# Two rectified steps in flight and top-8 rounds dealt out later in the index stage of a hybrid decoder layer

## Time and profile before

| | |
|---|---|
| median of 3 runs | 785.89 us |
| the profiled execution: time / span | 786.7 us / 784.8 us |
| TensorE busy | 694.6 us (88%) |
| VectorE busy | 411.7 us (52%) |
| ScalarE busy | 287.3 us (37%) |
| chain that ended last | TensorE 51%, VectorE 14%, DMA 8%, ScalarE 6% |
| stretch 99 to 186 us (index steps): TensorE / VectorE / ScalarE busy | 77.69 / 71.84 / 38.55 us of 87 us |
| stretch 183 to 345 us (attention units): TensorE / VectorE / ScalarE busy | 154.95 / 122.24 / 101.70 us of 162 us |

### The profile page before, as it was taken

The page is one execution under the profiler, slowest core; times in us unless marked ns, Lnnn a source line. Parts: engine busy times, 40 slices in busy tenths (PEclk is TensorE's granted clock), DMA queues, the critical chain, the costliest instruction groups (busy, mean ns, idle before and its releaser), DMA issues.

```text
span 784.8 us, 9728 instructions
## 1 busy us (share of the span) xinstructions
PE 694.6 (88%) x3451; PEld 442.2 (56%) x3451; DVE 411.7 (52%) x876; ACT 287.3 (37%) x514; POOL 121.7 (16%) x148
## 2 busy tenths in 40 slices
PE   1799979998998999999999799989979979788873
PEld 0347747666776777777887678863333323333321
DVE  2386867998888667654312646563542211121118
ACT  5132255244447778632231225343122211121223
POOL 3055852310002022000000001010121121111100
PEclk9999999999999999999999899999989999999998
DMA  9989740402303030303354172699999999999972
GB/s 332 398 304 379 257 172 1 117 11 98 108 0 108 1 108 1 108 1 108 108 215 156 57 268 82 247 403 390 419 422 420 418 421 419 420 419 414 407 312 107
DMA packets 50300, 179.27 MB, mean 228 GB/s; under 512 B 9624, under 2 KB 13826, under 8 KB 36428
## 3 DMA queue, kind: packets, MB, share of 16 engines
q1 hardware_dynamic: 44308, 166.26, 54.3%
q0 software_dynamic: 4784, 8.19, 2.9%
q10 hardware_dynamic: 1160, 4.20, 1.4%
HBM read 174.13 MB, written 12.59 MB: 238 GB/s over the span
## 4 chain that ended last, share of the span: by engine, by line
PE 51%; DVE 14%; DMA 8%; ACT 6%; issue 5%; SPq 5%; DVEq 0%; POOL 0%; ACTq 0%; POOLq 0%; PEldq 0%
PE psA L480 10%; PE psA L481 9%; PE psA L482 9%; PE psS L888 6%; PE psA L917 5%; SPq L1094 4%; PE psG L888 4%; DMA arena<-in_w_e_up_dram 3%; DVE mk_mem L1850 2%; DMA y_dram<-sig_mem,tables 2%; DVE m L1849 2%; DMA xn_dram<-sig_mem 1%; DMA arena<-in_w_out_dram 1%; DMA kv<-xn_dram,tables 1%; ACT arena_r L1317 1%
## 5 line engine op out<-in xcount | busy, mean ns | idle before, releaser
L480 PE MATMUL psA<-arena_r 128*128 128x512 f32 x320 | 130.6, 408 | 3.5 <-DVE arena_r L1798 2.9
L481 PE MATMUL psA<-arena_r 128*128 128x512 f32 x320 | 126.6, 396 | 0.0
L482 PE MATMUL psA<-arena_r 128*128 128x512 f32 x320 | 126.1, 394 | 0.0
L1798 DVE TENSOR_TENSOR arena_r<-arena,arena_r 128x1024 fp32r<-128x1024 f32 (+1 forms) x37 | 60.4, 1656 | 38.8 <-ACT arena_r L1317 37.8
L480 PEld LDWEIGHTS psA<-arena_r 128*128 128x128 f32 x320 | 61.2, 191 | 24.3 <-issue 12.1
L888 PE MATMUL psS<-arena,kv 128*64 128x512 f32 x224 | 63.1, 648 | 12.2 <-issue 9.8
L482 PEld LDWEIGHTS psA<-arena_r 128*128 128x128 f32 x320 | 61.2, 191 | 13.4
L481 PEld LDWEIGHTS psA<-arena_r 128*128 128x128 f32 x320 | 61.4, 192 | 12.0 <-issue 0.2
L888 PE MATMUL psG<-arena,kv 128*64 128x512 f32 x208 | 58.2, 612 | 4.8 <-issue 4.8
L1317 ACT CAST arena_r<-arena 128x1024 fp32r<-128x1024 f32 (+1 forms) x31 | 49.8, 1629 | 21.6 <-DMA arena<-in_w_in_dram 10.8
L2295 DVE TENSOR_TENSOR sig_mem<-sig_mem,psS 128x256 f32<-128x256 f32 x8 | 4.9, 611 | 81.3 <-ACT sig_mem L1636 81.3
(11 more groups left out here) (443 smaller groups left out, 1301.2 us busy)
## 6 DMA issues: line engine op xcount, KB each, us to landing
arena<-in_w_e_gate_dram SPq DMA_DIRECT2D x24, 1024.0 KB, 17.2
arena<-in_w_e_up_dram SPq DMA_DIRECT2D x24, 1024.0 KB, 19.8
arena<-in_w_in_dram SPq DMA_DIRECT2D x11, 2048.0 KB, 9.1
arena<-in_w_e_down_dram SPq DMA_DIRECT2D x12, 1024.0 KB
qs_mem<-in_w_e_down_dram SPq DMA_DIRECT2D x10, 1024.0 KB, 19.0
arena<-in_w_ada_dram SPq DMA_DIRECT2D x4, 2048.0 KB, 17.0
qT<-in_w_ada_dram SPq DMA_DIRECT2D x6, 1024.0 KB, 5.5
gvs<-in_w_ada_dram SPq DMA_DIRECT2D x5, 1024.0 KB, 6.6
```

The source lines that it names most:

```text
L480: nc.tensor.matmul(acc, lhs[0], rhs[0], start=start, stop=False)
L481: nc.tensor.matmul(acc, lhs[0], rhs[1], start=False, stop=False)
L482: return nc.tensor.matmul(acc, lhs[1], rhs[0], start=False, stop=stop)
L1798: V.tensor_tensor(lo[:, part], src[:, part], hi[:, part], ALU.subtract).then_inc(lo_ready, 4 if q is None else 1)
```

```diff
+INDEX_ROUNDS = (0, 0, 0, 0, 4, 3, 4, 3, 4, 2, 2, 0)
+UNIT_ROUNDS = (3, 2, 3, 2, 3, 2, 2, 2, 2, 2, 2, 1, 0, 0, 0, 0)
-WITH_PRODUCT = (0, 4, 5, 6, 8, 9, 10, 11)
+WITH_PRODUCT = (0, 2, 4, 5, 6, 8, 9, 10)
+INSIDE = (1, 3, 7, 11)
...
-        relu = gqk[:, 0:2, :]
+        relu = gqk[:, :, :].rearrange("p (b h) n -> p b h n", b=2)
...
-        hi_index = {1: [(dv, 0)], 2: [(dv, 1)], 3: [(dv, 2), (dv, 3)], 9: [(gq, 0), (gq, 1)], 10: [(gq, 2), (gq, 3)]}
-        lo_index = {4: [(dv, 0)], 5: [(dv, 1)], 6: [(dv, 2)], 7: [(dv, 3)], 10: [(gq, 0), (gq, 1)], 11: [(gq, 2), (gq, 3)]}
+        hi_index = {0: [(dv, 0), (dv, 1)], 2: [(dv, 2), (dv, 3)], 8: [(gq, 0), (gq, 1)], 9: [(gq, 2), (gq, 3)]}
+        lo_index = {4: [(dv, 0)], 5: [(dv, 1)], 6: [(dv, 2)], 7: [(dv, 3)], 9: [(gq, 0), (gq, 1)], 10: [(gq, 2), (gq, 3)]}
...
@@ inproj_split
                     if tt == 0 and k % 2 == 0:
                         split_wait(it, k // 2 + 1)
+                    if inside is not None and k == KD // 2:
+                        inside()
...
@@ TensorE, index steps
-            for n in range(3 * PAIRS):
+            def step_scores(n):
                 index_scores(1 + n // PAIRS, n % PAIRS)
-                if n in (1, 3):
+
+            for n in WITH_PRODUCT:
+                step_scores(n)
+                if n == 5:
+                    ada_turn(2)
+                fill.pop(0)((lambda: step_scores(n + 1)) if n + 1 in INSIDE else None)
+                if n in (0, 2):
...
-                if n == 1:
+                if n == 0:
                     ada_sum(2)
-                if n == 3:
-                    ada_turn(2)
-                if n in WITH_PRODUCT:
-                    fill.pop(0)()
...
@@ ScalarE, index steps
-            for n in range(3 * PAIRS):
+            def rectified(n):
...
+                    if n >= 2:
+                        act.wait_ge(relu_used, 2 * (n - 2) + hh + 1)
+                    nc.scalar.activation(relu[:, n % 2, hh, 0:w], s[:, 0:w], ACT.Relu, scale=64 ** -0.5).then_inc(relu_ready, 1)
...
+            for n in WITH_PRODUCT:
+                rectified(n)
+                if n + 1 in INSIDE:
+                    rectified(n + 1)
                 if n == 2:
                     mod_row(2)
...
@@ VectorE, index steps
-                some(4 if n < 3 * PAIRS - 1 else 2)
+                some(INDEX_ROUNDS[n])
...
-                if n == 4:
+                if n == 5:
                     mod_take(2)
...
@@ VectorE, attention units
-                    some(1)
+                    some(UNIT_ROUNDS[u] // 2)
...
-                    some(1)
+                    some((UNIT_ROUNDS[u] + 1) // 2)
```

More of the change, by code:

```diff
@@ L460, in _, with inproj @@
             ada_turn(0)
-            def inproj(it, tt):
+            def inproj(it, tt, inside=None):
                 if it in splits:
-                    return inproj_split(it, tt)
+                    return inproj_split(it, tt, inside)
                 ring_wait(pe, it)
@@ L486, in split_wait, with inproj_split @@
                 pe.wait_ge(lo_ready, split_at[key] + pieces)
-            def inproj_split(it, tt):
+            def inproj_split(it, tt, inside=None):
                 if it == ("in", O_DK):
@@ L560, in index_scores @@
                                      start=True, stop=True).then_inc(bank[f"S{hh}"].full, 1)
-            fill = [lambda tt=tt: (inproj(("in", O_DQ), tt), turn_stage("dk", tt)) for tt in range(TT)]
-            fill += [lambda tt=tt: (inproj(("in", O_DV), tt), turn_stage("dq", tt)) for tt in range(TT)]
-            for n in range(3 * PAIRS):
+            fill = [lambda inside, tt=tt: (inproj(("in", O_DQ), tt, inside), turn_stage("dk", tt)) for tt in range(TT)]
+            fill += [lambda inside, tt=tt: (inproj(("in", O_DV), tt, inside), turn_stage("dq", tt)) for tt in range(TT)]
+            def step_scores(n):
                 index_scores(1 + n // PAIRS, n % PAIRS)
-                if n in (1, 3):
+            for n in WITH_PRODUCT:
[4 more added lines that the diff above has]
+                if n in (0, 2):
                     r = n // 2
@@ L1387, in _ @@
             fill = [lambda tt=tt: do_dq(tt) for tt in range(TT)] + [lambda tt=tt: do_dv(tt) for tt in range(TT)]
-            for n in range(3 * PAIRS):
+            def rectified(n):
                 tq, hp = 1 + n // PAIRS, n % PAIRS
                 w = (tq + 1) * P
+                for hh in range(2):
+                    s, free = filled(act, ("idx", tq, hp), f"S{hh}")
+                    if n >= 2:
+                        act.wait_ge(relu_used, 2 * (n - 2) + hh + 1)
+                    nc.scalar.activation(relu[:, n % 2, hh, 0:w], s[:, 0:w], ACT.Relu, scale=64 ** -0.5).then_inc(relu_ready, 1)
+                    act.wait_ge(relu_ready, 2 * n + hh + 1)
+                    act.sem_inc(free, 1)
+            for n in WITH_PRODUCT:
+                rectified(n)
+                if n + 1 in INSIDE:
+                    rectified(n + 1)
                 if n == 2:
                     mod_row(2)
[L1393 to L1399, removed]
                 if n == 5:
@@ L1405, in _ @@
                     nc.scalar.activation(zz[:, 2, :, :], zz[:, 1, :, :], ACT.Ln, bias=1.0).then_inc(zexp_ready, 1)
-                if n in WITH_PRODUCT:
-                    fill.pop(0)()
+                fill.pop(0)()
                 for key, q in hi_index.get(n, ()):
@@ L1869, in _ @@
                     if h == 0:
-                        ins = V.tensor_scalar(acc, relu[:, hh, 0:w], wi[:, tq, 0:1], None, ALU.mult)
+                        ins = V.tensor_scalar(acc, relu[:, n % 2, hh, 0:w], wi[:, tq, 0:1], None, ALU.mult)
                     else:
-                        ins = V.scalar_tensor_tensor(acc, relu[:, hh, 0:w], wi[:, tq, h:h + 1], acc, ALU.mult, ALU.add)
+                        ins = V.scalar_tensor_tensor(acc, relu[:, n % 2, hh, 0:w], wi[:, tq, h:h + 1], acc, ALU.mult, ALU.add)
                     ins.then_inc(relu_used, 1)
```

## The result

The changed kernel took 793.2 us (median of 6 runs, 792.4 to 794.46) against 786.7 us for the kernel before (6 runs): a ratio of 1.0084, 95% interval 1.0071 to 1.0097. It is slower by 0.84%; the medians are 6.5 us apart.

What follows compares the result with a forecast made beforehand. TensorE was taken as nearly always busy, with VectorE setting when some work starts. 8 + 2.9 - 9 - 1 left about 1 us, perhaps 1 more from faster matmuls, less 0 to 2 in the units: 784.3 us, range 777.5 to 789.5.

Steps and rivals of the forecast that it cites:

- The opening gains about 8 us by the fourth product: Opening index steps: two products fit before step 4 where one did, so the fourth product ends about 8 us sooner.
- The waits of 3.3 us for score banks and 2.9 us for the last query weights go: Index stage, 99 to 186 us: TensorE waited 3.3 us for score banks and 2.9 us for query weights; the latter goes.
- The value product stalls for about 5 and 4 us, 9 in all: First value product, after step 6: TensorE waits about 5 and 4 us for VectorE's low pieces 2 and 3, 9 in all.
- Behind that product 2.9 us are gained for the query weights and 1 us for faster matmuls, and step 11's scores cost 1 us: Late index stage: 2.9 us gained for query weights, perhaps 1 us from unslowed matmuls; eleventh scores inside the last product add 1.
- The eight rounds cost 0 to 2 us in the units: Attention units: eight rounds of 1.3 to 1.4 us, VectorE slack about 1 us each; 0 to 2 us charged near linear-attention work.
- The strongest way to the other side: Value-product stalls plus 1.4 us delay in each of units 9 to 11 add up to 791 us; slower had chance 0.13.
- The difference carries to the end nearly unchanged: From the changed stages to the kernel's end: the gain was expected to carry through nearly unchanged.

## Why the prediction was wrong

The forecast was 784.3 us, in a range of 777.5 to 789.5, with "within 0.5%" the likeliest case and "slower" given 0.13. The kernel took 793.2 us, 0.84% slower than before.

**The main cause.** The loss is made in attention units 8 to 11, which took 53.5 us instead of 46.5, because the units got eight more of VectorE's top-8 rounds. The index stage was to pay for them, but it ended where it did before (0.1 us later, counted from its first scores). In it the first value product was started after step 6, while VectorE still wrote its weights' low pieces 2 and 3 at the ends of steps 6 and 7, and step 7's scores were put into the middle of that product. Each engine then waited for the other: TensorE 4.76 and 3.71 us, VectorE 2.28 and 5.86 us. That took the whole lead of the stage.

Two runs separate the parts. With the eight rounds left out (a kernel that does less of the selection) and the waits in the value product as they were, the kernel took 786.2 us instead of 793.2 (ratio to before 1.001, 0.9996 to 1.0023), and units 8 to 11 took 47.05 us. With all rounds kept and the low pieces of the value weights written up to two steps sooner, it took 785.8 us (0.9994, 0.998 to 1.0009). Either saving is as large as the loss.

VectorE has no more to do than before. The profile's stretches from 120 us to the scores of unit 12 for the kernel before, the changed one, and the one with the low pieces sooner (third busy time from the left: VectorE):

```profile
120.00:283.00 163.00, 152.38 (x802) 113.88 (x802) 138.62 (x352) 85.33 (x170) 24.47 (x37) 0.96 0.17 54
```

```profile
120.00:291.00 171.00, 153.42 (x782) 112.49 (x782) 139.00 (x351) 87.61 (x173) 24.51 (x37) 0.93 0.16 51
```

```profile
120.00:283.00 163.00, 149.27 (x778) 110.80 (x778) 140.87 (x351) 85.91 (x170) 26.74 (x36) 0.96 0.17 55
```

Its work is about the same, 139 to 141 us, and its idle time is 24.4, 32.0 and 22.1 us (length less busy). With equal work this difference in idle time is the difference in length told again, so it proves no cause. It says that the rounds dealt elsewhere change where this work lies and not how much of it there is.

**Step by step.**

- *The opening gains about 8 us by the fourth product.* Right in kind, a little large. The turn behind that product came at 134.88 us instead of 140.95, with the stage begun 0.6 us later: 6.7 us.
- *The waits of 3.3 us for score banks and 2.9 us for the last query weights go.* Right; neither is in the trace after.
- *The value product stalls for about 5 and 4 us, 9 in all.* Right, and close: 0.39, 4.76 and 3.71 us, 8.9 in all. The matmuls between and behind the stalls ran slower as well (0.63 instead of 0.39 us, granted clock 0.67), which was not in the sum. With the low pieces sooner, the time from the scores of step 6 to those of step 8 was 8.5 us instead of 21.0; of the 12.5 us between, 8.5 are waits and 4 are slower matmuls and their like. The sum still held in this term, partly by luck, since the kernel before had a wait of 1.30 us and slowed matmuls of its own in the same place. From the turn behind the fourth product to the one behind the fifth it took 11.67 us before and 20.57 after, 8.9 more.
- *Behind that product 2.9 us are gained for the query weights and 1 us for faster matmuls, and step 11's scores cost 1 us.* The net gain was 2.1 us instead of 2.9 (32.06 against 34.14 us to the scores of unit 1). The time between the scores of unit 0 and unit 1 fell by 4.7 us instead of 3.9, and the three products ahead of it took 2.7 us more instead of 1. The stage as a whole came to 6.7 - 8.9 + 2.1, which is 0.1 us later, where the forecast had it 2 us sooner; the largest part of this miss is the opening.
- *The eight rounds cost 0 to 2 us in the units, as VectorE has about 1 us of slack in each.* This is the step that failed: they cost 7.0 us. The slack was not there. In the kernel before VectorE was busy 44.95 of the 51 us from 186 to 237 us, but it waited for another engine for 0.3 us only; the rest were waits for its own results and short gaps between instructions. A round takes 1.25 us at 384 columns and 1.5 us at 512. Ahead of unit 8's GLA preparation now stood 19 rounds instead of 16, an estimated 2.5 us more (10 of 384 and 9 of 512 columns, against 2 and 14), and VectorE began this preparation 2.9 us later (238.25 against 235.34 us), 2.2 us later when counted from unit 8's scores. TensorE then waited 2.66 us for the decayed keys, and its granted clock from 237 us to unit 12 was 0.87 instead of 0.96. With the three extra rounds of units 0, 2 and 4 left out, unit 8 fell back from 13.0 to 10.0 us. The five rounds in units 9 to 11 stand ahead of GLA operations that TensorE needs; with those left out, units 9 to 11 fell from 40.5 to 35.4 us. In the kernel before with only the new deal of rounds, VectorE was hardly late, unit 8 took 10.2 us, and units 9 to 11 took 40.9.
- *The strongest way to the other side: the value product's stalls and a delay of 1.4 us in each of units 9 to 11 add up to 791 us.* That is the shape of what happened, without the 3.0 us that unit 8 lost to the rounds ahead of it. It had too small a chance, since every slack was taken unit by unit and not added up along VectorE.
- *The difference carries to the end nearly unchanged.* Right in the main: 7.8 us at the gate rows behind the units, 6.3 us at the end of the profiled executions.

**Is the rest of the change good for anything?** The new deal of rounds alone, in the kernel before, took 784.92 us (ratio 0.9978, 0.9961 to 0.9996): 5.4 us won in the index stage, 4.7 us given back in units 8 to 11. The reordering with the old deal of rounds took 798.1 us (1.0139, 1.011 to 1.0168). With the low pieces sooner, the reordered kernel has unit 1 10.9 us ahead of the kernel before and reaches unit 12 at the same time. So the expected gain exists, and it is all given back by unit 12, where TensorE waits for VectorE again (2.74 us in unit 8).

On the program order: the Trainium skill, "PSUM — Partial Sum Buffer", section "Engine vs sequencer instructions", says that matmuls start and complete in program order. The trace agrees in this place: step 7's scores, which needed nothing from piece 2, started 0.1 us after it landed.

## What to carry to other kernels

Putting a small task inside a large one makes it wait for all that the large one waits for. Before moving it, ask whether the engine that feeds the second half is also the one that needs the small task's output; if it is, the two engines may come to take turns, as they did here. And when work is moved off a busy engine's stage, add up that engine's work and idle time to the next place where others wait for it: slack smaller than one piece of the moved work is no slack, and the debt comes due at the next dependent stage. Time in which an engine isn't busy isn't slack by itself either: look at what it waits for. Here 6 of 51 us were not busy, and 0.3 us of them were a wait for another engine.

## What the runs showed of the hardware

VectorE's six multiplications of the GLA factors in unit 8 took 2.37 us in the kernel before and 3.43 us in the changed one, for the same shapes. In the changed kernel a GpSimd tensor operation of 1.27 us (245.72 to 246.99) fell among them; in the kernel before it began at 243.92, after they had ended. With the three extra rounds of units 0, 2 and 4 left out, the changed kernel shows the short form again, with the GpSimd operation after it:

```profile
240.85 2.37 DVE L1940 TENSOR_TENSOR qs_mem<-qs_mem,gqk 128x512 f32<-128x512 f32 x6
```

```profile
243.64 1.27 POOL L1218 TENSOR_TENSOR gvs<-gvs,rowb 128x512 f32<-128x512 f32 x1 [63.88 <-ACT gvs L1427]
```

With the five rounds of units 9 to 11 left out, and with the low pieces sooner, it is 3.43 us again, the GpSimd operation starting inside. In the other five of the eight kernels it is 2.37 us; in one of them, the kernel before with the new deal of rounds, the GpSimd operation began 0.3 us before the multiplications ended and took 1.43 us itself. So the full overlap goes with 1.06 us more on VectorE, most of the other's 1.27 us. This is what the Trainium skill, "SBUF — State Buffer", section "SBUF: two separate sides", describes: a VectorE operation with two SBUF inputs and a GpSimd operation that reads SBUF hold a shared port pair one at a time, and the loser is blocked for the whole instruction. The traces agree in kind. No run varied this overlap alone. As TensorE waited for these multiplications, its 1.06 us are a part of the 3 us that unit 8 lost.
